# Delta rule's steps: three products each with the keys and the inverse applied to the state, instead of u and w formed ahead

**Profiler page.** The page is one execution under the profiler, slowest core; times in us unless marked ns, Lnnn a source line. Parts: engine busy times, 40 slices in busy tenths (PEclk is TensorE's granted clock), DMA queues, the critical chain, the costliest instruction groups (busy, mean ns, idle before and its releaser), DMA issues. The chain is left out here.

```text
span 1355.7 us, 22652 instructions
## 1 busy us (share of the span) xinstructions
PE 1234.9 (91%) x9265; PEld 729.5 (54%) x9265; DVE 550.1 (41%) x1092; ACT 377.7 (28%) x687; POOL 110.0 (8%) x164
## 2 busy tenths in 40 slices
PE   6999889898999999999999998996999999999930
PEld 4444756565777476575856754553444444444410
DVE  3227644445301375656857544442111111111118
ACT  4264424242223251624416221111111111111103
POOL 0000000000000010100101000002222222222100
PEclk9999999999999999999999998997999999999975
DMA  5200000003000201101105043006899988898527
GB/s 220 68 0 14 22 18 2 2 2 104 10 1 1 79 18 32 32 17 31 33 9 206 5 145 124 31 17 232 286 325 326 324 316 318 309 324 319 201 103 301
DMA packets 114162, 167.04 MB, mean 123 GB/s; under 512 B 11286, under 2 KB 96796, under 8 KB 108956
## 3 DMA queue, kind: packets, MB, share of 16 engines
q1 hardware_dynamic: 104860, 148.98, 31.5%
q0 software_dynamic: 9216, 16.80, 3.3%
HBM read 157.34 MB, written 25.18 MB: 135 GB/s over the span
## 5 line engine op out<-in xcount | busy, mean ns | idle before, releaser
L750 PE MATMUL bank<-hT_or_x,w_three 128*128 128x512 f32 x384 | 177.8, 599 | 4.1 <-ACT gdn_raw L653 2.1
L2072 PE MATMUL bank<-w_gate_up_early,lru_w_or_z 128*128 128x512 f32 x256 | 115.7, 606 | 1.8 <-DVE lru_w_or_z L2183 1.8
L2072 PE MATMUL bank<-mixT,lru_w_or_z 128*128 128x512 f32 x256 | 112.5, 592 | 0.0
L750 PEld LDWEIGHTS bank<-hT_or_x,w_three 128*128 128x128 f32 x384 | 68.9, 192 | 70.0 <-issue 66.4
L2146 ACT ACTIVATE lru_w_or_z<-bank 128x512 f32<-128x512 f32 x32 | 19.1, 597 | 275.2 <-PE bank L2066 275.2
L1097 PE MATMUL bank<-hT_or_x,w_three 128*128 128x512 f32 x192 | 89.9, 607 | 0.0
L2221 DVE COPY ex_hid_t<-bank 128x256 f32<-128x256 f32 x32 | 13.6, 425 | 187.7 <-PE bank L2077 187.7
L2072 PEld LDWEIGHTS bank<-w_gate_up_early,lru_w_or_z 128*128 128x128 f32 x256 | 49.6, 194 | 64.6 <-issue 64.6
L2072 PEld LDWEIGHTS bank<-mixT,lru_w_or_z 128*128 128x128 f32 x256 | 48.6, 190 | 61.2 <-issue 61.2
L1092 PE MATMUL bank<-arena 64*64 64x64 f32 x1280 | 62.5, 222 | 6.0 <-ACT arena L1401 5.3
L603 POOL TENSOR_TENSOR gdn_work<-gdn_work,cons_sb 128x512 f32<-128x512 f32 x8 | 12.8, 1622 | 647.9 <-ACT gdn_work L675 647.9
(11 more groups left out here) (395 smaller groups left out, 1912.4 us busy)
## 6 DMA issues: line engine op xcount, KB each, us to landing
w_gate_up_early<-moe_w_gate SPq DMA_DIRECT2D x16, 1024.0 KB, 5.6
w_gate_up_early<-moe_w_up SPq DMA_DIRECT2D x16, 1024.0 KB, 10.2
w_down_early<-moe_w_down SPq DMA_DIRECT2D x16, 1024.0 KB, 12.1
mixT<-moe_w_gate SPq DMA_DIRECT2D x16, 1024.0 KB, 5.7
mixT<-moe_w_up SPq DMA_DIRECT2D x16, 1024.0 KB, 10.3
ex_w_down<-moe_w_down SPq DMA_DIRECT2D x16, 1024.0 KB, 12.1
w_three<-w_in SPq DMA_DIRECT2D x18, 512.0 KB, 3.8
fin_y<-expert_rows SPq DMA_DIRECT2D x8, 1024.0 KB, 13.3
```

Source lines behind the costliest of these rows:

```text
L750: ins = pe.matmul(self.bank[b0 + half][:], wqkv[:, m, kt, :], self.hT[:, kt, half * HALF:(half + 1) * HALF], start=kt == 0, stop=kt == KT - 1)
L2072: ins = pe.matmul(bank[gb][:], xt[:, b, kt, :], W[w][0][:, kt, :], start=kt == 0, stop=kt == KT - 1)
```

**Starting point.**

- time, median of 3 runs: 1356.2 us (1353.93 to 1357.15)
- profiled execution: 1357.68 us, span 1355.7 us
- busy: TensorE, its weight loads: 1234.9 us (91%), 729.5 us (54%)
- busy: VectorE, ScalarE, GpSimd: 550.1 us (41%), 377.7 us (28%), 110.0 us (8%)
- one head, 594.69 to 677.03 us: 82.34 us, TensorE busy 81.53, VectorE 53.67, ScalarE 32.39
- granted TensorE clock in it: 1.00 of full speed

**Reference program.**

```python
    kb = k * beta[..., None]
    lower = jnp.where(strict, jnp.einsum('bhncd,bhnsd->bhncs', kb, k) * decay, 0.0)
    rhs = jnp.concatenate([v * beta[..., None], kb * jnp.exp(g)[..., None]], axis=-1)
    sol = lax.linalg.triangular_solve(eye + lower, rhs, left_side=True, lower=True,
                                      unit_diagonal=True)
    u, w = sol[..., :DV], sol[..., DV:]
    ...
    def step(state, inp):
        q_c, k_c, u_c, w_c, g_c, a_c = inp
        v_new = u_c - jnp.einsum('bhcd,bhdv->bhcv', w_c, state)
        o_c = (jnp.einsum('bhcd,bhdv->bhcv', q_c * jnp.exp(g_c)[..., None], state)
               + jnp.einsum('bhcs,bhsv->bhcv', a_c, v_new))
        g_last = g_c[..., -1:]
        state = (state * jnp.exp(g_last)[..., None]
                 + jnp.einsum('bhcd,bhcv->bhdv', k_c * jnp.exp(g_last - g_c)[..., None], v_new))
        return state, o_c
```

**Patch.** The products `kbg` with the inverse (for `wt`) and the inverse with `vb` (for `u`) are taken out, with the copies of their results and the tile `kbg`. A step now has three products: `kn` with the state; VectorE scales the result by minus beta exp(g) and adds `vb`; the inverse (`tur`) with that; VectorE copies the result to `vn`; `kd` with `vn`, and the state's update as before. A projection stands behind each of the three, 24 in all: the 16 of the next head's q and the first 8 of k's; k's other 8 follow the state products, then 4 of v's, the turning of `og`, and v's next 4. v is projected to the banks that q used. In the last head the steps hold 20 output products (the odd steps three, the even ones two), and 6 instead of 10 stand ahead of the turning.

```diff
@@ -650,7 +650,7 @@
                 def raw_out(W, m):
                     W(act, "proj", m + 1)
                     for half in range(2):
-                        act.activation(raw[:, m, 3 + half * HALF:3 + (half + 1) * HALF], self.bank[(4, 6, 6)[m] + half][:],
+                        act.activation(raw[:, m, 3 + half * HALF:3 + (half + 1) * HALF], self.bank[(4, 6, 4)[m] + half][:],
                                        ACT.Copy).then_inc(S["raw"], 1)
 
                 def silu(W, m):
...
@@ -680,9 +680,6 @@
                             silu(W, 2)
 
                     self.solve_act(act, W, S, dict(tuc=tuc, ye=ye, tur=tur), between)
-                    for g in range(2):
-                        W(act, "u", g + 1)
-                        act.activation(flat(u, 4 * g, 4 * g + 4), self.bank[2 + g][:], ACT.Copy).then_inc(S["ue"], 1)
                     if not last:
                         raw_out(W1, 0)
                     W(act, "osq", 3)
...
@@ -725,13 +722,13 @@
                 zd(dve.tensor_copy(sm[:, 4, :, :], v4(self.bank[0][:, 32:64])))
                 zd(dve.tensor_tensor(sm[:, 5, :, :], sm[:, 4, :, :], scal[:, :, 0, :], ALU.subtract))
                 dve.wait_ge(Z["a"], 7)
-                zd(dve.tensor_tensor(scal[:, :, 3, :], scal[:, :, 4, :], scal[:, :, 1, :], ALU.mult))
                 zd(dve.tensor_scalar(scal[:, :, 5, :], scal[:, :, 4, :], -1.0, None, ALU.mult))
+                zd(dve.tensor_tensor(scal[:, :, 3, :], scal[:, :, 5, :], scal[:, :, 1, :], ALU.mult))
                 zd(dve.memset(st[:, 0, :], 0.0))
                 dve.memset(raw[:, :, 0:3], 0.0).then_inc(Z["pad"], 1)
                 dve.wait_ge(Z["pad"], 1)
-                tiles = dict(raw=raw, sq=sq, qn=qn, kn=kn, cv=cv, glb=glb, nn=nn, upd=upd, tuc=tuc, tur=tur, vb=vb, cvv=cvv, kd=kd, kbg=kbg,
-                             wt=wt, st=st, vn=vn, at=at, u=u, e=e, ei=ei, es=es, osb=osb, osq=osq, og=og, zs=zs, scal=scal, hs=hs,
+                tiles = dict(raw=raw, sq=sq, qn=qn, kn=kn, cv=cv, glb=glb, nn=nn, upd=upd, tuc=tuc, tur=tur, vb=vb, cvv=cvv, kd=kd,
+                             res=res, st=st, vn=vn, at=at, e=e, ei=ei, es=es, osb=osb, osq=osq, og=og, zs=zs, scal=scal, hs=hs,
                              taps=taps, ssum=ssum)
                 self.gdn_taps(dve, 0, waits(0), S, tiles)
                 for m in range(2):
...
@@ -801,7 +798,7 @@
             if lv == 2:
                 W(pe, "qn", 2)
                 for g in range(2):
-                    W(pe, "kv", 2 * g + 2)
+                    W(pe, "kv", g + 1)
                     for q in range(4):
                         ins = pe.matmul(bank[6 + g][:, col(q)], t["kn"][:, 4 * g + q, :], t["qn"][:, 4 * g + q, :], start=True, stop=True)
                     ins.then_inc(S["qk"], 1)
...
@@ -816,18 +813,11 @@
             ins.then_inc(S["trv"], 1)
         W(pe, "i_tf", 4)
         W(pe, "i_z", 1)
-        for g in range(2):
-            for q in range(4):
-                ins = pe.matmul(bank[4 + g][:, col(q)], t["kbg"][:, 4 * g + q, :], t["tur"][:, 4 * g + q, :], start=True, stop=True)
-            ins.then_inc(S["wt"], 1)
-        W(pe, "kv", 6)
-        for g in range(2):
-            for q in range(4):
-                ins = pe.matmul(bank[2 + g][:, col(q)], t["tur"][:, 4 * g + q, :], t["vb"][:, 4 * g + q, :], start=True, stop=True)
-            ins.then_inc(S["u"], 1)
-        W(pe, "wte", 2)
+        W(pe, "kv", 4)
         if not last:
             W1(pe, "w0", 16)
+            W1(pe, "w1", 16)
+            W(pe, "raw", 6)
         early = iter([(g, kt) for g in range(4) for kt in (0, 1, 6, 7, 2, 3, 4)])
 
         def output(n):
...
@@ -835,54 +825,51 @@
                 g, kt = next(early)
                 if g == 0:
                     pe.wait_ge(self.wo_landed[kt], 16)
-                if g == 2 and kt == 0:
-                    W(pe, "ue", 2)
                 self.out_product(pe, g, kt, kt == 0, False)
+
+        b0 = 4 if last else 0
+        project = iter([(0, 4, n) for n in range(2 * KT)] + [(1, 6, n) for n in range(2 * KT)])
+
+        def fill(n):
+            for _ in range(n):
+                self.gdn_project(pe, S, t["wqkv"], *next(project))
 
         for i in range(NG):
             W(pe, "st", i + 1)
-            pe.matmul(bank[6][:, 0:P], t["wt"][:, i, :], t["st"][:, i, :], start=True, stop=True).then_inc(S["ws"], 1)
-            if not last:
-                self.gdn_project(pe, S, t["wqkv"], 0, 4, 2 * i)
-            else:
-                output(1)
+            pe.matmul(bank[b0][:, 0:P], t["kn"][:, i, :], t["st"][:, i, :], start=True, stop=True).then_inc(S["ks"], 1)
+            output(1) if last else fill(1)
+            W(pe, "rr", i + 1)
+            pe.matmul(bank[b0 + 1][:, 0:P], t["tur"][:, i, :], t["res"][:, i % 2, :], start=True, stop=True).then_inc(S["tr"], 1)
+            output(1) if last else fill(1)
             W(pe, "vn", i + 1)
-            pe.matmul(bank[7][:, 0:P], t["kd"][:, i, :], t["vn"][:, i, :], start=True, stop=True).then_inc(S["sk"], 1)
-            if not last:
-                self.gdn_project(pe, S, t["wqkv"], 0, 4, 2 * i + 1)
-            else:
-                output(1)
-        b0 = 4 if last else 0
+            pe.matmul(bank[b0 + 2][:, 0:P], t["kd"][:, i, :], t["vn"][:, i, :], start=True, stop=True).then_inc(S["sk"], 1)
+            output(i % 2) if last else fill(1)
         for g in range(2):
             for q in range(4):
-                ins = pe.matmul(bank[b0 + g][:, col(q)], t["qn"][:, 4 * g + q, :], t["st"][:, 4 * g + q, :], start=True, stop=True)
+                ins = pe.matmul(bank[b0 + (3, 0)[g]][:, col(q)], t["qn"][:, 4 * g + q, :], t["st"][:, 4 * g + q, :], start=True, stop=True)
             ins.then_inc(S["qs"], 1)
-            if last and g == 1:
+            if g == 1:
                 W(pe, "st", 9)
             for q in range(4):
-                ins = pe.matmul(bank[b0 + 2 + g][:, col(q)], t["at"][:, 4 * g + q, :], t["vn"][:, 4 * g + q, :], start=True, stop=True)
+                ins = pe.matmul(bank[b0 + 1 + g][:, col(q)], t["at"][:, 4 * g + q, :], t["vn"][:, 4 * g + q, :], start=True, stop=True)
             ins.then_inc(S["av"], 1)
+        output(6) if last else fill(8)
         if not last:
 
-            W(pe, "st", 9)
-            W1(pe, "w1", 16)
-            for n in range(2 * KT):
-                self.gdn_project(pe, S, t["wqkv"], 1, 6, n)
-        else:
-            output(10)
+            W1(pe, "raw", 2)
+            W1(pe, "w2", 16)
+            for n in range(4):
+                self.gdn_project(pe, S, t["wqkv"], 2, 4, n)
         W(pe, "og", 2)
         for g in range(2):
             for q in range(4):
                 ins = pe.transpose(bank[b0 + g][:, col(q)], t["og"][:, 4 * g + q, :], ident)
             ins.then_inc(S["ot"], 1)
-        if not last:
-
-            W1(pe, "raw", 4)
-            W1(pe, "w2", 16)
-            for n in range(KT):
-                self.gdn_project(pe, S, t["wqkv"], 2, 6, n)
+        if last:
+            output(2)
         else:
-            output(2)
+            for n in range(4, KT):
+                self.gdn_project(pe, S, t["wqkv"], 2, 4, n)
         W(pe, "mx", 2)
 
     def gdn_dve(self, dve, h, W, W1, last, S, t):
...
@@ -927,7 +914,6 @@
                 for g in range(2):
                     W(dve, "trk", g + 1)
                     dve.tensor_tensor(grp(t["kd"], g), four(6 + g), wide(2, g), ALU.mult).then_inc(S["kv"], 1)
-                    dve.tensor_tensor(grp(t["kbg"], g), four(6 + g), wide(3, g), ALU.mult).then_inc(S["kv"], 1)
             if lv == 1:
                 for g in range(2):
                     W(dve, "qk", g + 1)
...
@@ -937,26 +923,27 @@
         self.solve_dve(dve, W, S, t, between)
         for g in range(2):
             W(dve, "trv", g + 1)
+            if g == 0:
+                W(dve, "kv", 2)
             dve.tensor_tensor(grp(t["vb"], g), four(6 + g), wide(4, g), ALU.mult).then_inc(S["kv"], 1)
-        for g in range(2):
-            W(dve, "wt", g + 1)
-            dve.tensor_copy(t["wt"][:, 4 * g:4 * g + 4, :].rearrange("p a b -> p (a b)"), bank[4 + g][:]).then_inc(S["wte"], 1)
         dve.memset(t["st"][:, 0, :], 0.0).then_inc(S["st"], 1)
-        W(dve, "ue", 2)
+        b0 = 4 if last else 0
         for i in range(NG):
-            W(dve, "ws", i + 1)
-            dve.tensor_tensor(t["vn"][:, i, :], t["u"][:, i, :], bank[6][:, 0:P], ALU.subtract).then_inc(S["vn"], 1)
+            W(dve, "ks", i + 1)
+            dve.scalar_tensor_tensor(t["res"][:, i % 2, :], bank[b0][:, 0:P], hs[:, 3, i:i + 1], t["vb"][:, i, :],
+                                     ALU.mult, ALU.add).then_inc(S["rr"], 1)
+            W(dve, "tr", i + 1)
+            dve.tensor_copy(t["vn"][:, i, :], bank[b0 + 1][:, 0:P]).then_inc(S["vn"], 1)
             W(dve, "st", i + 1)
             W(dve, "sk", i + 1)
-            dve.scalar_tensor_tensor(t["st"][:, i + 1, :], t["st"][:, i, :], hs[:, 6, i:i + 1], bank[7][:, 0:P],
```

(38 more changed lines are left out.)

**Estimate beforehand.** The prediction took TensorE to bound the delta stage, so work and new waits count in full: +2.3 us a head, +7 in three, and +5 in the last, together +12 us, giving 1368 us, range 1360 to 1375.

**Outcome.** Slower: a run takes 1.1% more time than it did.

| | before | after |
|---|---|---|
| median | 1356.04 us (5 runs, 1353.93 to 1357.15) | 1370.38 us (5 runs, 1367.77 to 1371.12) |
| ratio | | 1.0106, 95% interval 1.0092 to 1.0119 |
| span of the profiled execution | 1355.7 us | 1369.3 us |
| TensorE busy | 1234.9 us | 1230.4 us |

The kernel became 14.3 us slower although TensorE is busy for 4.5 us less. The 13.6 us between the two spans are found by following TensorE's records from landmark to landmark. "Turning" is a transpose by TensorE; the delta stage is the part of the program that holds the four heads.

What follows compares the result with a forecast made beforehand.

Steps and rivals of the forecast that it cites:

- Work on TensorE: Delta stage: sixteen products a head go and eight come, net -1.8 us a head, -7 us in four heads.
- Three hops in a step stay covered in the loop: Steps of the delta stage: three hops a step, each with a projection behind it, stay covered, so no new wait.
- The wait for vb: Start of a head's steps: they now wait for vb, +1.3 us, less 0.2 for the old wait on u.
- The move of k's projections: State products to next head's sums of squares, first three heads: adds 6.9 us, gives back 3.9, so +3.0 a head.
- The way to the other side: ScalarE and VectorE, free earlier, bring the next head's squares forward enough to hide the move: 1353 us; faster given 0.10.
- The last head: Last head: -1.8 us work, +1.1 for vb, +2.7 for four uncovered steps, +3.0 until og: +5 us.
- The clock, the term that was not in the sum: After the new gaps: a drop of the granted clock would add a few us, not counted in the +12 us.

**Why the prediction was right.**

The prediction said 1368 us, 12 more than before; the kernel took 1370.4, 14.3 more. The main cause: the change takes 8 products of 0.22 us (1.8 us) a head off TensorE but strips the cover from what VectorE and ScalarE make for it, so that TensorE stands idle for 20.0 us in four new waits where it waited 2.1 before. The largest is the one for the square of the next head's k, 2.4 us in each of three heads: with k's convolution, which lies on the way to it, nearly left out, that wait was gone and the kernel took 1360.0 us. With the projections moved as in the change and nothing taken from the products (eight of k's sixteen go into the steps, four of v's ahead of the turning of `og`), the old kernel became 11.3 us slower by itself.

Step by step:

- **Work on TensorE.** Said: 16 products a head go and 8 come, -1.8 us a head. It held: without the wait of 0.30 us before and those of 1.18, 0.78 and 2.36 us after, a head at full clock took 82.04 us before and 80.27 after. With k's convolution nearly left out, and the waits for vb and og still there, a head took 81.94 us, under the 82.33 of before.
- **Three hops in a step stay covered in the loop.** Said: each product that hands a step on has a projection of 0.87 us behind it. They did: the steps run without a gap, a product every 1.08 us, 3.24 to a step.
- **The wait for vb** (v scaled by beta, which the first step now needs). Said 1.3 us a head; it is 1.18. With one projection put ahead of it and k's convolution nearly left out, so that no 2.4 us gap stood in the head, 0.86 us a head came back.
- **The move of k's projections.** Said: og comes 11.2 us after the state products and the square of k 18.2 us after, against 14.7 us of work, for 3.0 us a head more. In the trace og is ready 11.2 us after and the sums of squares start 18.1 us after, against 15.0 us of work, with gaps of 0.78 and 2.36. An undisturbed head went from 82.34 to 84.59 us, +2.25 where +2.3 was said.
- **The way to the other side.** It was that the engines, free earlier, bring the squares forward enough. They did bring them forward, to 18.1 from 22.1 us after the state products, but not enough: ScalarE copied k's values early and then waited 2.53 us for VectorE, which makes og and only then k's convolution, the reason that the prediction gave against it. VectorE was busy for 14.94 of the 15.81 us up to the end of that convolution.
- **The last head.** Said +5 us. The four uncovered updates of the state are there, at 0.89 us from product to next step where about 0.9 was said, and the wait for og is 2.69 us where 3.0 was said; from turning of v to the router it grew by 7.0 us, of which 1.7 are the next point.
- **The clock, the term that was not in the sum.** The prediction only said that a fall would add a few us. In the profiled execution it fell behind three of the gaps: the eight records of the sums of squares took 5.34 and 5.27 us instead of 3.67, and from the turning of the last og to the output products behind it (805.40 to 810.96) 5.56 us passed instead of 3.82. Together 5.0 us. The delta stage lost 16.6 us in the traces; without these 5.0 it is 11.6, against 12 in the sum. The stages that the change does not touch gave back 3.0 us between these two executions. That is no more than their scatter: over seven profiled executions they took 432.6 to 434.8 us ahead of the delta stage and 547.5 to 550.9 behind it. So a part of the closeness in the total is luck, as 5.0 us that were not in the sum met 3.0 us of scatter the other way; the 11.6 against 12 is not.

Putting k's projections back behind the steps was no way out: the kernel took 1376.6 us, with 25 updates of the state waited for at 0.5 us each.

**What to carry to other kernels.**

Work that fills a bound engine's time is also a cover for the chains of others: before it is moved, add up what must be ready at the point it leaves, from the last event that starts that chain to the first instruction that needs it. When a product is split into dependent ones, each new hop needs a filler of its own, and the fillers come out of some other place's cover. Price a new gap on TensorE above its length, as the clock may fall behind it: in the profiled executions here six of nine gaps of 2.4 us cost about 1.65 us more.

**What the runs showed of the hardware.**

- The granted clock fell behind some gaps of 2.36 us and not behind others, in the same code. In the profiled executions: behind two of three in the changed kernel, one of three with the projections moved in the old kernel, three of three with a projection ahead of the wait for vb. Each fall cost about 1.65 us, the next eight 128x512 records taking 5.3 us instead of 3.67, and ahead of each gap TensorE had been idle for another 0.78 us some 5 us earlier. Where the 2.36 us gap was taken away and only the 0.78 stayed, all three stood at full speed. Behind the last head's gap of 2.69 us it fell in the changed kernel and not with a projection ahead of the wait for vb. The Trainium skill, "TensorE: Matmul & The Clock Gate", Part 1, has a clock of two levels, 1.2 and 2.4 GHz, that is lowered unless TensorE is busy, with the point of change varying from run to run; the traces agree, as single microseconds behind a gap show 0.50 and 1.00 of full speed, and the values of 0.69 and 0.66 are means of 5 us stretches over both. What decides at a given gap stays open.
- Such falls may be why the kernels with this gap scatter. The four runs with the projections moved in the old kernel took 1362.5, 1363.3, 1368.5 and 1369.2 us at granted clocks, over the whole run, of 0.969, 0.970, 0.967 and 0.966; the five with k's convolution nearly left out took 1358.5 to 1360.9. The slower pair had the lower clock, by about 0.003; as a stretch at half speed costs half its length and lowers the mean by as much, that is about 4 us of the 6 between the pairs, an estimate. Where in those runs the clock fell is not shown, as only one run of each kernel was profiled.
- A dependent round from TensorE to VectorE and back costs more than its instructions: from the last product of an uncovered step to the next step's first 0.89 us pass (776.76 to 777.65), of which the update of the state is 0.35:

```profile
776.76 0.38 PE L845 MATMUL bank<-gdn_work 128*128 128x128 f32 x2
777.65 0.49 PE L839 MATMUL bank<-gdn_work 128*128 128x128 f32 x2 [0.51 <-DVE gdn_work L939]
...
777.25 0.35 DVE L939 SCALAR_TENSOR_TENSOR gdn_work<-gdn_work,gdn_head_scal,bank 128x128 f32<-128x128 f32 x1 [0.86 <-PE bank L845]
```
